# Expert weights of a mixture-of-experts stage loaded two experts at a time in 8 KB runs

## The edit

A load now covers two experts and half the rows of one weight, so a partition gets two runs of 8 KB; it is still 2 MB. TensorE takes two loads at a time (`get_four`) to have the four experts of the round, and releases both slots after the group's last matmul. Rows keep their own order within a partition, since k = 4c + r (for w1, w3) and 2c + r (for w2) number the same rows as before. The memory projection's two loads of 1 MB in 1 KB runs become one load of 2 MB in runs of 16 KB, for which the memory tokens are transposed with a stride; its slot is released after the value half. The four loads of spatial matrices become one.

```diff
-                                        m.kvmem[:, t * D + (c + i) * P:t * D + (c + i + 1) * P], m.ident[:, :])
+                                        m.kvmem[:, t * D:(t + 1) * D].rearrange("p (n k) -> p k n", k=8)[:, c + i, :],
+                                        m.ident[:, :])
...
-        def up_chunk(w, q, c):
-            return experts, w[4 * q:4 * q + 4].rearrange("e (p c r) n -> p e c (r n)", c=4, r=2)[:, :, c, :]
-
-        def down_chunk(q, r):
-            return experts, w2[4 * q:4 * q + 4].rearrange("e (p r) n -> p e r n", r=4)[:, :, r, :]
+        def up_chunk(w, e, c):
+            return experts, w[e:e + 2].rearrange("e (p c r) n -> p e c (r n)", c=2, r=4)[:, :, c, :]
+
+        def down_chunk(e, c):
+            return experts, w2[e:e + 2].rearrange("e (p c r) n -> p e c (r n)", c=2, r=2)[:, :, c, :]
...
-            for c in range(4):
-                chunks += [up_chunk(w1, q, c), up_chunk(w3, q, c)]
+            two = (4 * q, 4 * q + 2)
+            for c in range(2):
+                chunks += [up_chunk(w, e, c) for w in (w1, w3) for e in two]
             if q in (1, 2):
-                chunks += [cols(T["w_mem_kv_2"][q - 1], c)[0:2] for c in (0, S)]
+                chunks.append((lambda t: t.rearrange("p (c n) -> p c n", c=KT),
+                               T["w_mem_kv_2"][q - 1].rearrange("(p c) n -> p c n", c=KT)))
             if q == 3:
-                chunks += [(lambda t: t[:, 0:3 * P].rearrange("p (g s) -> p g s", g=3),
-                            T["a_w_s_2"][0, i:i + 3].rearrange("g t s -> t g s")) for i in range(0, 12, 3)]
-            chunks += [down_chunk(q, r) for r in range(4)]
+                chunks.append((lambda t: t[:, 0:12 * P].rearrange("p (g s) -> p g s", g=12),
+                               T["a_w_s_2"][0].rearrange("g t s -> t g s")))
+            chunks += [down_chunk(e, c) for c in range(2) for e in two]
...
+    def get_four(self):
+
+        each = []
+        for _ in range(2):
+            w, i = self.get_m()
+            each += self.own if w is None else [w[:, 0:SLOT // 2], w[:, SLOT // 2:]]
+        return each, (i - 1, i)
...
-            for c in range(4):
+            for c in range(2):
                 if q > 0:
-                    pe.wait_ge(*s["m_xe"].of((q, 0 if c < 2 else 4)))
+                    pe.wait_ge(*s["m_xe"].of((q, 4 * c)))
                 for hb in (h1, h3):
...
-                    for r in range(2):
-                        k = 2 * c + r
+                    each, chunk = self.get_four()
+                    for r in range(4):
+                        k = 4 * c + r
                         for e in range(4):
...
-                    last.then_inc(*used.up(i, ("up", q)))
-                if c == 1 and q > 0:
+                    last.then_inc(*used.up(*chunk, ("up", q)))
+                if c == 0 and q > 0:
                     combine(q - 1)
...
-            for r in range(4):
-                w, i = self.get_m()
...
+            for c in range(2):
+                each, chunk = self.get_four()
+                for r in range(2):
...
-                last.then_inc(*used.up(i, ("down", q)))
+                last.then_inc(*used.up(*chunk, ("down", q)))
```

More of the change, by code:

```diff
@@ L1353, in experts @@
         def experts(t):
-            return t.rearrange("p (e n) -> p e n", e=4)
-        def up_chunk(w, q, c):
-            return experts, w[4 * q:4 * q + 4].rearrange("e (p c r) n -> p e c (r n)", c=4, r=2)[:, :, c, :]
-        def down_chunk(q, r):
-            return experts, w2[4 * q:4 * q + 4].rearrange("e (p r) n -> p e r n", r=4)[:, :, r, :]
+            return t.rearrange("p (e n) -> p e n", e=2)
+        def up_chunk(w, e, c):
+            return experts, w[e:e + 2].rearrange("e (p c r) n -> p e c (r n)", c=2, r=4)[:, :, c, :]
+        def down_chunk(e, c):
+            return experts, w2[e:e + 2].rearrange("e (p c r) n -> p e c (r n)", c=2, r=2)[:, :, c, :]
         chunks = []
         for q in range(NQ):
-            for c in range(4):
-                chunks += [up_chunk(w1, q, c), up_chunk(w3, q, c)]
+            two = (4 * q, 4 * q + 2)
+            for c in range(2):
+                chunks += [up_chunk(w, e, c) for w in (w1, w3) for e in two]
             if q in (1, 2):
-                chunks += [cols(T["w_mem_kv_2"][q - 1], c)[0:2] for c in (0, S)]
+                chunks.append((lambda t: t.rearrange("p (c n) -> p c n", c=KT),
+                               T["w_mem_kv_2"][q - 1].rearrange("(p c) n -> p c n", c=KT)))
             if q == 3:
-                chunks += [(lambda t: t[:, 0:3 * P].rearrange("p (g s) -> p g s", g=3),
-                            T["a_w_s_2"][0, i:i + 3].rearrange("g t s -> t g s")) for i in range(0, 12, 3)]
-            chunks += [down_chunk(q, r) for r in range(4)]
+                chunks.append((lambda t: t[:, 0:12 * P].rearrange("p (g s) -> p g s", g=12),
+                               T["a_w_s_2"][0].rearrange("g t s -> t g s")))
+            chunks += [down_chunk(e, c) for c in range(2) for e in two]
         self.chunks_m = chunks
@@ L1384, in load_m @@
             for j in range(2):
-                sp.dma_start(self.own[j].rearrange("p (e n) -> p e n", e=2), src[:, 2 * j:2 * j + 2]).then_inc(
-                    *ring[k].up(i, by=16))
+                sp.dma_start(self.own[j], src[:, j]).then_inc(*ring[k].up(i, by=16))
     def get_m(self):
@@ L1569, in memory @@
             w, i = self.get_m()
-            w = by_cols(w)
+            w = w.rearrange("p (c n) -> p c n", c=KT)
             b = ps.take(("km", layer), s["m_kv_out"], ("k", layer))
@@ L1576, in memory @@
                                      start=(c == 0), stop=(c == KT - 1))
-            last.then_inc(*used.up(i))
-            w, i = self.get_m()
-            w = by_cols(w)
+            last.then_inc(*used.up(("km", layer)))
             b = ps.take(("vm", layer), s["m_kv_out"], ("v", layer))
@@ L1583, in memory @@
                 for c in range(KT):
-                    last = pe.matmul(b.t[:, t * S:(t + 1) * S], memT3[:, c, t * P:(t + 1) * P], w[:, c, :],
+                    last = pe.matmul(b.t[:, t * S:(t + 1) * S], memT3[:, c, t * P:(t + 1) * P], w[:, c, S:2 * S],
                                      start=(c == 0), stop=(c == KT - 1))
@@ L1594, in pe_round @@
             pe.wait_ge(*h3.was)
-            for c in range(4):
+            for c in range(2):
                 if q > 0:
-                    pe.wait_ge(*s["m_xe"].of((q, 0 if c < 2 else 4)))
+                    pe.wait_ge(*s["m_xe"].of((q, 4 * c)))
                 for hb in (h1, h3):
[L1599 to L1603, removed]
-                    for r in range(2):
-                        k = 2 * c + r
+                    each, chunk = self.get_four()
+                    for r in range(4):
+                        k = 4 * c + r
                         for e in range(4):
-                            last = pe.matmul(hb.t[32 * e:32 * e + 32, :], xe[:, k, 32 * e:32 * e + 32], ws[e][:, r, :],
-                                             start=(k == 0), stop=(k == 7))
-                    last.then_inc(*used.up(i, ("up", q)))
-                if c == 1 and q > 0:
+                            last = pe.matmul(hb.t[32 * e:32 * e + 32, :], xe[:, k, 32 * e:32 * e + 32],
+                                             each[e][:, r * 512:(r + 1) * 512], start=(k == 0), stop=(k == 7))
+                    last.then_inc(*used.up(*chunk, ("up", q)))
+                if c == 0 and q > 0:
                     combine(q - 1)
@@ L1623, in pe_round @@
             if q == 3:
+                wsr, chunk = self.get_m()
                 for i in range(0, 12, 3):
-                    wsr, chunk = self.get_m()
                     b = ps.take(("ws", i), s["m_ws"], i)
@@ L1628, in pe_round @@
                     for j in range(3):
-                        last = pe.transpose(b.t[:, j * P:(j + 1) * P], wsr[:, j * P:(j + 1) * P], m.ident[:, :])
+                        last = pe.transpose(b.t[:, j * P:(j + 1) * P], wsr[:, (i + j) * P:(i + j + 1) * P], m.ident[:, :])
                     last.then_inc(*used.up(chunk, ("ws", i)))
@@ L1634, in pe_round @@
             pe.wait_ge(*s["m_hT"].of(q))
-            for r in range(4):
[L1636 to L1641, removed]
-                last.then_inc(*used.up(i, ("down", q)))
+            for c in range(2):
+                each, chunk = self.get_four()
+                for r in range(2):
+                    for h, b in enumerate(two):
+                        for e in range(4):
+                            at = (2 * c + r) * P + 32 * e
+                            last = pe.matmul(b.t[32 * e:32 * e + 32, :], m.gT[:, at:at + 32],
+                                             each[e][:, r * D + h * 512:r * D + (h + 1) * 512],
+                                             start=(c + r == 0), stop=(c + r == 2))
+                last.then_inc(*used.up(*chunk, ("down", q)))
         combine(NQ - 1)
@@ L1675, in act_round @@
```

(3 more changed lines are left out.)

## What the kernel has to compute

```python
def expert_block(args):
    xb, e = args
    return (jax.nn.silu(xb @ w1[e]) * (xb @ w3[e])) @ w2[e]   # w1, w3: 1024 x 512, w2: 512 x 1024
...
kv = mem @ w_kv          # 1024 x 512, once for each of the two later layers
k, v = jnp.split(kv, 2, axis=-1)
...
w = w_s * causal[None]   # 12 matrices of 128 x 128
```

## Where the time went without the edit

| what | value |
|---|---|
| median of 3 runs | 1850.5 us (1849.86 to 1851.84) |
| profiled execution | 1850.86 us, span 1849.5 us, granted TensorE clock 0.896 |
| TensorE busy | 1426.7 us (77%) |
| L1607 matmuls (w1, w3) | 325.6 us busy, idle before them 242.2 us, of which 241.5 us until a load of `big` landed |
| L1640 matmuls (w2) | 128.6 us busy, idle before them 56.4 us, of which 45.2 us until a load of `big` landed |
| main DMA queue | 205840 packets, 537.18 MB |
| all packets | 206524: 94944 under 2 KB, 206432 under 8 KB |
| loads of `big` from w1, w3, w2 | 191 of 2048 KB, 24.1 us from issue to landing (median) |

### Its profile

The page is one execution under the profiler, slowest core; times in us unless marked ns, Lnnn a source line. Parts: engine busy times, 40 slices in busy tenths (PEclk is TensorE's granted clock), DMA queues, the critical chain, the costliest instruction groups (busy, mean ns, idle before and its releaser), DMA issues. The chain is left out here.

```text
span 1849.5 us, 21422 instructions
## 1 busy us (share of the span) xinstructions
PE 1426.7 (77%) x9510; PEld 969.8 (52%) x9510; DVE 605.7 (33%) x777; ACT 411.5 (22%) x551; POOL 59.7 (3%) x78
## 2 busy tenths in 40 slices
PE   7998877676666656566666566779899989979997
PEld 7987734142122212221212122258799979869996
DVE  5556601001000100010101010155754465674455
ACT  4554300000000000000000000044333335434432
POOL 3000000000000000000000000010200020020001
PEclk9998999997787888897878887789899989989999
DMA  9432789999999999999999999964555534336540
GB/s 304 139 137 108 301 347 401 406 404 403 409 409 410 409 409 409 409 409 409 409 409 409 409 409 409 393 213 140 186 189 194 183 114 160 115 131 203 191 160 24
DMA packets 206524, 540.13 MB, mean 292 GB/s; under 512 B 8576, under 2 KB 94944, under 8 KB 206432
## 3 DMA queue, kind: packets, MB, share of 16 engines
q1 hardware_dynamic: 205840, 537.18, 76.8%
q10 hardware_dynamic: 592, 1.58, 0.2%
HBM read 537.69 MB, written 1.05 MB: 291 GB/s over the span
## 5 line engine op out<-in xcount | busy, mean ns | idle before, releaser
L1607 PE MATMUL bank<-big,xe 128*32 128x512 f32 x2032 | 325.6, 774 | 242.2 <-DMA big<-in_w_dram 241.5
L260 DVE TENSOR_TENSOR lo<-raw,hi 128x2048 fp32r<-128x2048 f32 (+1 forms) x114 | 260.4, 2291 | 218.2 <-ACT hi L253 218.1
L1607 PEld LDWEIGHTS bank<-big,xe 128*32 128x32 f32 x2032 | 63.6, 126 | 495.0 <-DMA big<-in_w_dram 327.0
L101 PE MATMUL bank<-xT,hi 128*128 128x256 f32 x880 | 254.9, 290 | 17.0 <-DVE xT L1132 16.0
L102 PE MATMUL bank<-xT,hi 128*128 128x256 f32 x880 | 252.5, 287 | 0.0
L103 PE MATMUL bank<-xT,lo 128*128 128x256 f32 x880 | 252.3, 287 | 0.0
L253 ACT CAST hi<-raw 128x2048 fp32r<-128x2048 f32 (+1 forms) x114 | 216.0, 1901 | 53.3 <-PE bank L103 48.7
L1710 DVE TENSOR_TENSOR x<-bank,x 128x512 f32<-128x512 f32 x64 | 44.2, 691 | 543.5 <-PE bank L1565 543.5
L101 PEld LDWEIGHTS bank<-xT,hi 128*128 128x128 f32 x880 | 172.4, 196 | 21.1 <-DVE xT L1132 10.5
L102 PEld LDWEIGHTS bank<-xT,hi 128*128 128x128 f32 x880 | 172.6, 196 | 0.7
L103 PEld LDWEIGHTS bank<-xT,lo 128*128 128x128 f32 x880 | 172.4, 196 | 0.0
(11 more groups left out here) (333 smaller groups left out, 1732.2 us busy)
## 6 DMA issues: line engine op xcount, KB each, us to landing
big<-in_w_dram SPq DMA_DIRECT2D x191, 2048.0 KB, 24.1
raw<-in_w_ffn_in_dram SPq DMA_DIRECT2D x44, 1024.0 KB, 5.1
raw<-in_w_ffn_out_dram SPq DMA_DIRECT2D x22, 1024.0 KB, 4.9
raw<-in_w_in_dram SPq DMA_DIRECT2D x16, 1024.0 KB, 9.6
raw<-in_b_w_in_dram SPq DMA_DIRECT2D x10, 1024.0 KB, 5.1
raw<-in_w_mix_out_dram SPq DMA_DIRECT2D x8, 1024.0 KB, 8.8
raw<-in_a_w_in_dram SPq DMA_DIRECT2D x7, 1024.0 KB, 13.6
raw<-in_w_out_dram SPq DMA_DIRECT2D x4, 1024.0 KB, 4.8
```

Of the source, the lines that this page charges most:

```text
L101: self.matmul(out, ah, bl, start=start, stop=False)
L260: dve.tensor_tensor(self.lo_[i % NB][:, 0:k], self.raw_[self.slot(i)][:, 0:k], self.hi_[i % NB][:, 0:k].bitcast(F32), ALU.subtract).then_i ...
L1607: last = pe.matmul(hb.t[32 * e:32 * e + 32, :], xe[:, k, 32 * e:32 * e + 32], ws[e][:, r, :], start=(k == 0), stop=(k == 7))
```

## Expected

The DMA engines were taken to bound the kernel: 24 to 29 us saved on packets and 2 us on memory weights, against about 2 us at the start and 1.92 us at the end, net 25 us less: 1826 us, range 1816 to 1853.

## Timing with the edit

New time over old: 0.9881, so faster.

The changed kernel takes 1829.5 us (median of 4 runs, 1827.96 to 1830.56); the kernel before, on the same chip, 1851.2 us (1849.86 to 1853.41). The ratio is 0.9881, with a 95% interval of 0.9864 to 0.9898, so it is 1.2% faster, 21.7 us. The profiled execution took 1827.96 us, with a span of 1826.5 us.

The account below looks back on a forecast made before the run.

Parts of the forecast that it names:

- What bounds the stream: Experts' weight stream: DMA engines bound it, share 1.03 at 409 GB/s, TensorE busy 122 of 200 us; only transfer time counts.
- The price of a packet: DMA engines: each packet costs about 9 ns beyond its bytes, estimated from slower stretches with 1 KB and 512-byte runs.
- The saving of 24 to 29 us: Experts' weight stream: sixteen packets fewer per engine save 0.13 to 0.16 us a load, over some 184 loads.
- The memory weights in 16 KB runs: Memory weight loads: longer runs give 2 us more saving.
- The first release of a pair of slots: Start of the stream, where the DMA waits for first releases: the first slot comes free about 2 us later.
- The last group: End of the stream: the last group after the last landing is twice as long, 1.92 us more.
- The term that was too small: Cost at the end of the stream: only the last group's doubled length was counted, 1.92 us more.
- The strongest way to the other side: Experts' stream: engines pay the same for every 4 KB of a longer run, so 1853 us; chance about a quarter.

## Review

### Why the prediction was right, and which term was too small

The main cause of the measured outcome is the number of DMA packets: a load of 2 MB costs 4.98 us in runs of 8 KB against 5.13 us in runs of 4 KB, because each packet takes about 9 ns of its engine's time beside its bytes. With everything else of the change kept and the runs alone set back to 4 KB, the kernel took 1859.1 us against 1829.5 us, and its rate fell from 421 to 409 GB/s. No run separates whether these 9 ns are spent in the engine or at the memory that it reads.

- **What bounds the stream.** The prediction held that in the stream of the experts' weights only transfer time counts, since the DMA engines' share was 1.03 and TensorE was busy 122 of 200 us. Right: the stream became 26.1 us shorter with TensorE's work unchanged, and TensorE still waited 244.1 us for the loads of w1 and w3.
- **The price of a packet.** It was estimated at 9 ns from the dip that the memory weights (1 KB runs) and the spatial matrices (512-byte runs) left in the rate before. The runs give it directly. A load is 131,072 bytes on each of 16 engines: 32 packets of 4 KB in 5.127 us are 160.2 ns each, 16 of 8 KB in 4.981 us are 311.3 ns each. Twice 160.2 less 311.3 is 9.1 ns. With w1 and w3 in runs of 2 KB, 64 packets in 5.43 us are 84.8 ns each, where this line gives 84.7. The packets' own times in the trace of the changed kernel show no cut at 4 KB either: the median packet of 8 KB took 312 ns and that of 16 KB (memory weights) 613 ns. The saving of 24 to 29 us that the prediction drew from this for some 184 loads was right: with the runs alone set back to 4 KB the stream took 28.8 us more, of which 1.7 us is a slower last group at a lower granted clock (0.68 against 1.00). That the estimate met 9 ns so closely is partly luck: it rests on dips of 3 to 7 GB/s in rates read to whole GB/s, which leaves it open by 1 to 2 ns.
- **The memory weights in 16 KB runs.** Predicted 2 us less; with them put back to 1 KB runs, and the spatial matrices to four loads, the stream took 4.4 us more, of which the slower last group is 1.7 us and 2.7 us are left.
- **The first release of a pair of slots.** Predicted 2 us later, since TensorE must finish two loads before either slot is free. SyncE's first new load came 1.99 us after the first w1 matmul before (236.64 after 234.65) and 3.70 us after it now (239.38 after 235.68): 1.7 us.
- **The last group.** Predicted 1.92 us more; its 32 matmuls took 3.64 us against 1.92 for 16.
- **The term that was too small.** The prediction counted only that longer group at the end. The turn behind it, from the last w2 matmul to the next stage's first, also grew by 4.5 us, from 19.9 to 24.4 us. The next stage's first weights overlap two ring slots whose last contents, with 200 loads, were w1 and w3 rows of the last round; merging the memory and spatial loads left 195, so these slots ended with the last w2 pair, and the loads were issued only when that pair was done (1178.89 us; before, 21 us ahead of the end of the last group). ScalarE then waited 5.3 us for them, against 0.9 us before, and the squares for the norm, which the turn needs, stood behind its casts of these weights. With these weights moved to buffers over other slots the turn took 19.3 us and the kernel 1823.8 us; with the merged loads split again (200 loads) it took 19.2 us and 1827.1 us. So the mechanism of the stream was right, and the net was 21.7 us instead of 25. That it came so near is in part luck: beside the 26.1 us of the stream and the 4.5 us of the turn, 1.0 us was lost ahead of the first w1 matmul and 2.4 us were won in the next stage, neither of them forecast.
- **The strongest way to the other side,** that an engine pays the same for every 4 KB of a longer run, fell: 49,500 packets of 8 KB or more are counted, and the rate rose. Its price for that case, 1853 us, was low by 6 us: with the runs alone set back to 4 KB and the pairs kept the kernel took 1859.1 us, and again the 4.5 us of the turn make up most of the difference.

The next stage took 625.3 to 625.7 us in the kernels with runs of 4 or 2 KB and 623.3 to 623.8 us in the others, with the same code; its mean granted clock was 0.96 in the kernel before and 0.97 in the changed one. Why the clock came out so was not tried, and these 2 us stay open.

The Trainium skill, page "DMA: Bandwidth & Descriptors", section "Where 436 GB/s comes from", puts the ceiling of the 16 ports through which the engines reach SBUF at 435 GB/s. What is left here without the cost of packets, the slope of 4096 bytes in 151.1 ns between 4 and 8 KB on each of 16 engines, is 434 GB/s by estimate, so the trace agrees.

### What to carry to other kernels

Where a stream of loads keeps the DMA engines full, the cost of a packet can be read from the kernel itself: compare the rate in a stretch with short runs to that with long ones, divide the time lost by the extra packets of one engine, and price the longer run with it before writing it; rates read more finely than to whole GB/s make this surer. When the number of loads through a ring changes, look up which slot is freed last and what the next stage puts over it; where the ring stands at its end can cost more than the loads saved (here 4.5 us against some 2.7 us). Taking loads in pairs from a ring of seven did not let the stream run dry here (421 GB/s, and 413 GB/s only where the spatial matrices pass), and its price showed only at the two ends, 1.7 us at each.

### What the runs showed of the hardware

Packets of 2, 4 and 8 KB lie closely on one line (84.8, 160.2 and 311.3 ns), and no step shows at 4 KB. The length of a run also changes how long SyncE itself is held by an issue. The first row is of the kernel before, the second of the changed one (loads of `big`, issue time in ns: min/median/max):

```profile
L92 SPq DMA_DIRECT2D big<-in_w_dram x191: 367/4917/7391, 173.8 to 1177.7; - x191
```

```profile
L92 SPq DMA_DIRECT2D big<-in_w_dram x191: 367/368/11127, 174.9 to 1149.1; - x191
```

With 512 packets a load the median issue takes 4.9 us, about the time of one load; with 256 packets it takes 0.37 us, for the same bytes. In the kernel with runs of 4 KB in pairs it is 4.9 us again, so it goes with the packets and not with the order of releases. The issue alone is not what takes so long: the shortest is 0.37 us with either number of packets, and the first loads, into an empty queue, were issued in that time; so the rest reads as a wait for room in the queue. Nothing shows that it slowed the stream, where the DMA engines' share was 1.03.
